# Token-major products 512 columns wide over half the rows, norms by token tile, and casts and memory statistics at other places on ScalarE

## The diff under test

1. `wide` takes the place of `columns` for the token-major products: 512 columns and half of the rows (512) per chunk, still 1 MB. A product of 512 columns is two chunks, part 0 (features 0 to 511) and part 1; each token tile has a PSUM bank of its own, and each part is 24 matmuls of 512 columns (12 for each tile). Tile 0's bank is full half a part before tile 1's. A new semaphore frees part 0's slot.
2. The norms run by token tile: tile 0's is made whole before tile 1's last bank is read, and the last operation of tile 1 is in two halves (`x_part`, `x_ready`), with PE's transposes and the last output transfer following the halves.
3. The casts of gates 10 to 19 and of three of out's four parts go from DVE to ACT (`gate_high`, `wide_high`).
4. ACT's statistics of mem stand before level 0.
5. Ahead of the stick-breaking loop `split_for` has 2 in the place of 1.

```diff
+            def wide(name, l, c, w, c0=0, arrivals=None, mid=None, scalar=()):
+                ps = {}
+                for part in range(2):
+                    ends_at = (name, l, c, T - 1) if part else (name, l, c, "part")
+                    rows = w[part * HALF:(part + 1) * HALF, c0 + c * 512:c0 + (c + 1) * 512]
+                    w_h, w_l = (a.rearrange("p (k n) -> p k n", k=KT // 2) for a in next_split(
+                        eng, [(0, None, rows.rearrange("(k p) n -> p k n", p=P))], ends_at, scalar=2 * c + part in scalar))
...
+                    for t in range(T):
+                        key = (name, l, c, t)
...
+                        for k in range(KT // 2):
+                            kk = part * KT // 2 + k
+                            if arrivals and t == 0 and kk * len(arrivals) % KT == 0:
+                                eng.wait_ge(*arrivals[kk * len(arrivals) // KT])
+                            for i, (a, b) in enumerate(((hH, w_h), (hH, w_l), (hL, w_h))):
+                                last = mm(ps[t][:, :], a[:, kk, t * P:(t + 1) * P], b[:, k, :], start=kk == 0 and i == 0,
+                                          stop=kk == KT - 1 and i == 2)
+                        if part:
+                            last.then_inc(*fills(key))
+                    if part == 0:
+                        last.then_inc(part_done, 1)
...
-                for j in range(NCH):
-                    columns(("out", l, j), [rows8(io["w_out"][l], j * CW, CW)], True,
-                            arrivals=[(merged, nth(pe, merged)) for _ in range(NCH)] if j == 0 else None)
+                for c in range(2):
+                    wide("out", l, c, io["w_out"][l], scalar=(1, 2, 3),
+                         arrivals=[(merged, nth(pe, merged)) for _ in range(NCH)] if c == 0 else None)
...
+                copy_out(("hq", l), hq)
+                if l == 0:
+                    eng.wait_ge(m_loaded, 16)
+                    rms_stats(XM, tiles(MT[:, :, :]), D, m_rstd, 6)
                 load_table(EXP_TANH)
-                copy_out(("hq", l), hq)
...
-                        if l == 0:
-                            eng.wait_ge(m_loaded, 16)
-                            rms_stats(XM, tiles(MT[:, :, :]), D, m_rstd, 6)
...
+                def gate_high(g):
...
+                    eng.wait_ge(*landed_at(splits[n]))
+                    eng.wait_ge(*done_at(split_prev[n]))
+                    act(split_tiles(split_slot[n])[0], ring[:, splits[n] % RING, :], ACT.Copy).then_inc(act_high, 1)
...
                 for g in range(GSLOTS, GSLOTS + MEAN_AT):
                     gate(g)
+                    gate_high(g + 2)
...
+                for c in range(2):
+                    cols = slice(c * 512, (c + 1) * 512)
+                    for t in range(T):
+                        key = ("out", l, c, t)
+                        split_for(key, 2 if (c, t) == (0, 1) else 1)
+                        eng.wait_ge(half_squared, nth(ve, half_squared))
...
+                        stt(XN[:, t, cols], banks[items[key][0]][:, :], 0.5, gain[:, 0, cols], ALU.mult, ALU.mult).then_inc(*empties(key))
+                        eng.wait_ge(*emptied_at(key))
+                        if c == 0:
+                            continue
+                        eng.wait_ge(rstd_ready, nth(ve, rstd_ready))
+                        for d0, d1, done in ((0, D, x_half),) if t == 0 else ((0, HALF, x_part), (HALF, D, x_ready)):
+                            stt(X[:, t, d0:d1], XN[:, t, d0:d1], rstd[:, t:t + 1], X[:, t, d0:d1], ALU.mult, ALU.add).then_inc(done, 1)
+                            eng.wait_ge(done, own(done))
...
-            split_for(("sv2", NCH - 1))
+            split_for(("sv2", 0, 1, T - 1), 2)
```

More of the change, by code:

```diff
@@ L720, in _ @@
                     second_layer(i - 7)
[L721 to L724, removed]
+            wide("vm", 0, 0, w_ab, o_vm, mid=lambda: turned(len(ropes)))
             eng.wait_ge(*emptied_at("kcc"))
@@ L809, in _ @@
                     full_pv(i - 6)
-            for j in range(NCH):
-                columns(("mix", 0, j), [rows8(io["ab_w_out_2"][0], j * CW, CW)], True,
-                        arrivals=[emptied_at(("fo", i)) for i in range(KT)] if j == 0 else None)
+            for c in range(2):
+                wide("mix", 0, c, io["ab_w_out_2"][0], arrivals=[emptied_at(("fo", i)) for i in range(KT)] if c == 0 else None)
             def moe(l):
-                transposes(("mT", l), X, x_half, x_ready)
+                transposes(("mT", l), X, x_half, x_ready, x_part)
                 eng.wait_ge(rw_split, nth(pe, rw_split))
@@ L1081, in _ @@
                 columns(("sk", c), [rows8(w_sb, D + c * CW, CW)])
-            for c in range(NCH):
-                columns(("sv2", c), [rows8(w_sb, 2 * D + c * CW, CW)], True)
+            for c in range(2):
+                wide("sv2", 0, c, w_sb, 2 * D)
             def sb_qk(h):
@@ L1128, in _ @@
                     sb_pv(i - 4)
-            for j in range(NCH):
-                columns(("mix", 1, j), [rows8(io["sb_w_out_2"][0], j * CW, CW)], True,
-                        arrivals=[(out_split, 2 * i + 2) for i in range(KT // 2)] if j == 0 else None)
+            for c in range(2):
+                wide("mix", 1, c, io["sb_w_out_2"][0], arrivals=[(out_split, i + 1) for i in range(KT)] if c == 0 else None)
             moe(1)
@@ L1444, in _, with wide_high @@
                     gate(g)
+                    gate_high(g + 2)
+                def wide_high(name, l, c, part):
+                    n = wide_split[name, l, c, part]
+                    eng.wait_ge(*landed_at(splits[n]))
+                    eng.wait_ge(*done_at(split_prev[n]))
+                    act(split_tiles(split_slot[n])[0], ring[:, splits[n] % RING, :], ACT.Copy).then_inc(act_high, 1)
+                    eng.wait_ge(act_high, own(act_high))
+                wide_high("out", l, 0, 1)
                 for j in range(NCH):
@@ new lines, in _ @@
+                        eng.wait_ge(half_squared, own(half_squared))
+                        if c == 0:
+                            continue
+                        eng.wait_ge(*emptied_at(("out", l, 0, t)))
+                        act(small[:, 2 + t:3 + t], squares[:, t, 1:2], ACT.Ln, scale=1.0 / D,
+                            bias=stat[:, 12 + t:13 + t]).then_inc(se_done, 1)
+                        eng.wait_ge(se_done, own(se_done))
+                        act(rstd[:, one], small[:, 2 + t:3 + t], ACT.Exp, scale=-0.5).then_inc(rstd_ready, 1)
@@ L1473, in _ @@
+                        eng.wait_ge(rstd_ready, own(rstd_ready))
+                    if c == 0:
+                        wide_high("out", l, 1, 1)
             if stop == "block1":
@@ L1548, in _ @@
                     spread_values()
[L1549 to L1552 removed]
+            for t in range(T):
+                copy_out(("vm", 0, 0, t), VM[:, t, :])
             def soft_exps(i):
```

180 lines of the change are left out of this document (85 added, 95 removed).

## The computation

```python
# block 1, twice (l = 0, 1)
h = rmsnorm(x, norm_pre[l])
parts = split_cols(h @ w_in[l])                        # 17 products of 256 columns
mem_kv = rmsnorm(mem, mem_norm[l]) @ w_mem_kv[l]
ys = hgrn2(...), conformer(...), short_conv(...), window_attention(...), memory_attention(..., mem_kv)
merged = sum(sigmoid(h @ w_gate[l, n]) * (ys[n] @ w_branch[l, n]) for n in range(5))
x = x + rmsnorm(merged @ w_out[l], norm_post[l])       # "out"
# block 2
x = layer_norm(ALPHA * x + nsa_and_moba(x) @ ab_w_out_2)          # "mix 0"; one of its values: "vm"
x = layer_norm(ALPHA * x + experts_0(x))                          # "ffn 0"
q, k, v = x @ sb_w_in_2                                           # v is "sv2"
x = layer_norm(ALPHA * x + stick_breaking(q, k, v) @ sb_w_out_2)  # "mix 1"
x = layer_norm(ALPHA * x + experts_1(x))                          # "ffn 1"
```

## Where the time went without the edit

| | |
|---|---|
| median of 3 runs | 1502.73 us (1498.62 to 1504.64) |
| profiled execution, its own time | 1503.92 us |
| its span in the trace | 1502.1 us |
| granted PE clock, mean | 0.97 of full speed |
| busy | PE 93%, DVE 77%, ACT 35%, POOL 2% |

### One profiled run, no edit

The page is one execution under the profiler, slowest core; times in us unless marked ns, Lnnn a source line. Parts: engine busy times, 40 slices in busy tenths (PEclk is TensorE's granted clock), DMA queues, the critical chain, the costliest instruction groups (busy, mean ns, idle before and its releaser), DMA issues.

```text
span 1502.1 us, 23908 instructions
## 1 busy us (share of the span) xinstructions
PE 1391.0 (93%) x9796; PEld 1267.2 (84%) x9796; DVE 1163.8 (77%) x1493; ACT 532.0 (35%) x844; POOL 23.4 (2%) x49
## 2 busy tenths in 40 slices
PE   6899999997999999998999989999989978999997
PEld 6888888997998988998998678888779957888876
DVE  6788699877898898877767887577886578758777
ACT  4432331013332231012212605555631191455563
POOL 1000100000000000000100000000000000000000
PEclk9999999998999999999898989999989998999998
DMA  7435553543444543542553043578855504368882
GB/s 249 139 113 169 205 164 127 193 141 127 140 151 158 172 137 116 196 166 88 164 164 116 1 140 113 203 258 297 285 194 187 176 1 140 113 203 271 287 290 99
DMA packets 206123, 249.72 MB, mean 166 GB/s; under 512 B 5770, under 2 KB 191370, under 8 KB 206016
## 3 DMA queue, kind: packets, MB, share of 16 engines
q1 hardware_dynamic: 200256, 227.66, 46.1%
q0 software_dynamic: 5072, 18.73, 3.5%
q10 hardware_dynamic: 688, 1.82, 0.3%
HBM read 246.09 MB, written 2.10 MB: 165 GB/s over the span
## 4 chain that ended last, share of the span: by engine, by line
PE 58%; DVE 27%; ACT 7%; DMA 5%; issue 2%; SPq 0%; DVEq 0%; ACTq 0%
PE bank L436 37%; DVE wL L1739 8%; PE bank L632 3%; PE bank L1012 3%; DVE wH L1737 3%; DMA ring<-in_moe_w_down 3%; PE bank L955 2%; DVE proj L1909 2%; ACT wH L1595 2%; DMA ring<-in_moe_w_up 2%; DVE work L1928 1%; PE bank L750 1%; PE bank L467 1%; DVE XHL L1739 1%; PE bank L993 1%
## 5 line engine op out<-in xcount | busy, mean ns | idle before, releaser
L436 PE MATMUL bank<-hH,wH 128*128 128x256 f32 x1616 | 471.7, 292 | 23.0 <-DVE wL L1739 16.9
L1739 DVE TENSOR_TENSOR wL<-ring,wH 128x2048 fp32r<-128x2048 f32 x182 | 415.3, 2282 | 72.8 <-ACT wH L1595 68.7
L436 PE MATMUL bank<-hL,wH 128*128 128x256 f32 x1616 | 460.4, 285 | 0.0
L436 PE MATMUL bank<-hH,wL 128*128 128x256 f32 x1616 | 460.0, 285 | 0.0
L436 PEld LDWEIGHTS bank<-hH,wH 128*128 128x128 f32 x1616 | 313.2, 194 | 35.2 <-DVE wL L1739 26.9
L436 PEld LDWEIGHTS bank<-hL,wH 128*128 128x128 f32 x1616 | 313.4, 194 | 0.8
L436 PEld LDWEIGHTS bank<-hH,wL 128*128 128x128 f32 x1616 | 313.1, 194 | 0.0
L1737 DVE CAST wH<-ring 128x2048 fp32r<-128x2048 f32 x118 | 143.7, 1218 | 31.3 <-PE bank L436 23.9
L1595 ACT ACTIVATE wH<-ring 128x2048 fp32r<-128x2048 f32 x64 | 122.9, 1920 | 58.6 <-PE bank L1012 18.5
L436 PE MATMUL bank<-wH,hH 128*128 128x256 f32 (+1 forms) x400 | 116.2, 291 | 3.1 <-DVE hL L2084 3.1
L436 PE MATMUL bank<-wH,hL 128*128 128x256 f32 (+1 forms) x400 | 114.7, 287 | 0.0
(11 more groups left out here) (437 smaller groups left out, 2182.8 us busy)
## 6 DMA issues: line engine op xcount, KB each, us to landing
ring<-in_w_gate SPq DMA_DIRECT2D x40, 1024.0 KB, 5.2
ring<-in_w_in SPq DMA_DIRECT2D x34, 1024.0 KB, 5.4
ring<-in_moe_w_down SPq DMA_DIRECT2D x32, 1024.0 KB, 5.1
ring<-in_moe_w_gate SPq DMA_DIRECT2D x40, 512.0 KB, 4.0
ring<-in_moe_w_up SPq DMA_DIRECT2D x40, 512.0 KB, 5.0
ring<-in_moe_w_gate SPq DMA_DIRECT2D x12, 1024.0 KB, 5.4
ring<-in_moe_w_up SPq DMA_DIRECT2D x12, 1024.0 KB, 5.8
ring<-in_sb_w_in SPq DMA_DIRECT2D x12, 1024.0 KB, 5.1
```

The lines of the kernel that those rows point to most:

```text
L436: last = mm(ps[:, m * CW:m * CW + (width if token_major else S)], a, b, start=k == 0 and i == 0, stop=k == KT - 1 and i == 2)
L1739: tt(low, raw_w, high, ALU.subtract).then_inc(split_ready, 1)
```

## Expected

PE, busy 1391 of 1502.1 us, was taken as the bound, leaving about 111 us of waits besides its pace and clock. Terms of -27.5 us gave 1475.2, and half of 2 uncounted us gave 1474, range 1466 to 1487.

## Timing with the edit

The edit saved 1.7% of the run time.

The changed kernel takes 1478.56 us at the median (1473.55 to 1479.07, 4 runs), the kernel before in the same measurement 1500.67 (1497.61 to 1504.64): a ratio of 0.983, 95% interval 0.9807 to 0.9853. Two later measurements of the same two kernels gave 0.9823 (0.9798 to 0.9849) and 0.9813 (0.9793 to 0.9833), 27.2 and 29.2 us less. The profiled execution took 1479.07 with a span of 1477.2.

What follows compares the result with a forecast made beforehand.

Steps and rivals of the forecast that it cites:

- The start, -7.0: Before cz: moving mem's statistics ahead of level 0 shortens PE's wait by 5.3 us; full clock afterwards gives 1.7.
- the late level: Rival at the start: each table load holds ACT a second 1.28 us, level 0 comes late; 1480 us, chance 0.05.
- Out and its tails, -7.0 and -7.7: Out in layers 0 and 1: 4.0 us each from wait, clock and width; tails 3.0 and 3.7 us shorter.
- the slots' rival: Wide products: splitting a part takes over 5.45 us, so PE waits in each part; up to 1510 us, chance 0.04.
- Mix 0 and mix 1, -3.1 each: Block 2's mix products end 1.4 us earlier by width, and the tails to the routers shorten by 1.7.
- Sv2 and the loop, +1.0: Sv2 gains 1.2 us from width, but the split ahead of the stick-breaking loop delays it by 2.2.
- Width, 0.6 per product: Wide products: 48 matmuls of 512 columns at 227 ns replace 96 of 256 at 121 ns, 0.6 us less each.
- Left at nothing: Gates' casts (at most -1 us), ffn's norms and the halved last transfer (0 to -1 together) counted as zero.
- The forecast's fastest case, 1468: Whole kernel: all of -2 us from uncounted terms and another 4 from DVE's relief in the gates.
- The sum, -27.5: Whole kernel: start, out, mix, vm (-0.6) and sv2 terms together, giving 1475.2 us on the median's scale.
- One of my own signs of being wrong: Whole kernel: PE's clock falls in other places instead of staying full where waits were removed; no size given.
- The first rival: Waits move downstream: later stages give back half the tails' gains and the clock falls as before; 1484 us, chance 0.24.

Runs made afterwards that it cites:

- all banks read first: Changed kernel, but block 2's layer norms (mix and ffn) read all banks before normalising tile 0 and tile 1: 1471.31 us, ratio 0.9779.
- 256 columns: Changed kernel with wide products issuing two matmuls of 256 columns for one of 512, except each bank's first and last: 1486.2 us, ratio 0.9848.
- the statistics alone: Kernel before with only ScalarE's statistics of mem moved ahead of level 0: 1497.06 us, ratio 0.9944.
- both edits: Changed kernel with sv2's split inside the stick-breaking loop and PE transposing the identity during norm waits: 1475.83 and 1473.23 us, ratios 0.9797 and 0.9794.

## Afterwards

### Why the prediction was right, step by step

- **The start, -7.0:** right, 7.2 in the trace of the changed kernel and 7.0 with this part alone. Level 0 started at 44.86, and DVE did not wait for it. A load at 43.56 was followed by the next operation at 44.86, 1.30 later, as in the earlier trace rows: no drain shows, and the late level is refuted.
- **Out and its tails, -7.0 and -7.7:** right. Out from the stage before it gained 3.8 in layer 1 and 4.8 in layer 0 (once the stretch at 166 us is left out, which cost 3.0 in other traces), tails 3.1 and 3.9. The full clock inside out was as forecast, and in out and mix 0 PE did not wait between parts (busy 22.60 of 22.65 and 22.07 of 22.07 us), so the slots' rival is refuted. DVE waited for ACT's cast twice in out of each layer, up to 2.57 us, and PE was not held by it. Apart from the width, these terms rest on the traces of before and after: no run undid them one by one, so which part of the new norm shortened the tails is argued, not shown.
- **Mix 0 and mix 1, -3.1 each:** measured about 2.4 each. The width gave 1.2 of the 1.4 that I had put in, and the tail was over-sized: 1.1 in place of 1.7. Tile 0 before tile 1 gives only 0.5 there, as shown with all banks read first: in either order DVE works without a break from the end of the product to the last half of x, and the order only moves some of tile 0's work ahead of that end. My sum had x ready 6.7 us after the end where DVE's rows have 7.05 (869.81), and 1.35 from there to the router where 1.6 went by.
- **Sv2 and the loop, +1.0:** right. The delay of 2.2 is shown to the tenth. The +1.9 of the table sets 4.0 us at 1.2 GHz behind sq against 1.9 before; at equal time at 1.2 GHz it is +0.9 by the estimate above, and sv2's own products are 1.25 shorter (21.95 from first matmul to last, where 23.20 went by).
- **Width, 0.6 per product:** right. The window with 256 columns decides against the isolated gap of the Trainium skill's page "TensorE: Matmul & The Clock Gate" (section "Back-to-back issue gap"), by which a product would have gained 0.12.
- **Left at nothing:** rightly. The gates' casts show no gain. The experts 0 and ffn 0 took 228.65, 229.23 and 229.93 in the three traces of the changed kernel, 229.74 in the kernel before and 230.41 with the statistics alone: 0.8 us shorter at the mean, within what single traces differ by. (The forecast's fastest case, 1468, should have been 1469: 1474 already holds half of those 2 us.)
- **The sum, -27.5, against -24.9 in the spans:** the step that was missing is that the kernel's own stretches at 1.2 GHz don't stand still. The stage after out of layer 1 should have lost 2.0 and got 1.1 longer, and at equal time at 1.2 GHz it lost 1.5 to 2.0; in the next two traces of the same program it was 5.7 and 3.1 shorter than in this one. The stretch at 166 us worked the other way, by 3.0. I had priced the clock's return only at the places whose waits I removed (and there it came). One of my own signs of being wrong, that the clock falls in other places instead, is there in part: 691.0 to 694.5, 701.3 to 711.5 and 749.1 to 752.5 in the changed kernel, where the same stage of the kernel before has 726.1 to 732.9. That the total came out so near is partly luck, since these differences of single traces cancel; the terms for the start, the width and the loop are the ones that experiments show.
- **Open:** the last experts took 2.5 us more than before in this trace. The kernel before with the statistics alone, the same code here, took 220.5, so the change as such is not shown to be the cause. The clock goes with most of it: the three traces of the changed kernel have 4.0 to 4.8 us at 1.2 GHz in this stage and took 220.8 to 221.0, the two with none (kept busy, and all banks read first) took 217.9 and 218.2, and the kernel before has 2.3. But the run with 256 columns took 217.6 with 2.8, so it is not settled.

The first rival, waits that move downstream, is there only in the clock's part, in some executions more than in others, and not by the tails. The time lies 4.6 us above the forecast of 1474 and 5.4 below this rival's 1484.

### What to carry to other kernels

Look for a short chain that stands behind work it doesn't need, on the engine that is idle otherwise: the statistics of mem, moved by a few rows of a list, gave 7 of 25 us, and the sums made from start times in the trace met it within a few tenths. Price a split or a cast that moves ahead of a loop by what it itself must wait for. And before a difference of 3 us between two traces is given to an edit, take the same kernel again, or compare stages that spent the same time at the lower clock: here one stage alone varied by 5.7 us, and what looked like 1.1 us lost was 1.5 to 2.0 gained.

### What the runs showed of the hardware that I had not expected

The places where PE's clock falls to 1.2 GHz vary between executions of one program (17.0, 3.4 and 10.2 us in the first 62 us of one stage). Keeping PE busy with transposes of the identity through the waits kept the clock at full speed behind mix 0 and ffn 0 in the first such run, and brought the time at 1.2 GHz in the span down from 86.7 to 49.1 us. The waits themselves, which are DVE's, did not get shorter (8.67 us at mix 0 in both); three stages behind the norms got 6.0 us shorter, two other stages 2.5 us longer. In the two runs with both edits a stretch of 3.4 us follows behind mix 0 all the same (868.3 to 871.7 and 869.1 to 872.5).
